# Decode attention with all eight heads in one score tile: zero-padded queries, one bias product and one transpose of probabilities per page

### Which function is being tuned?

```python
k_past = cache_k[page_table].reshape(nb, -1, N_ATT_HEADS, HEAD_DIM)
v_past = cache_v[page_table].reshape(nb, -1, N_ATT_HEADS, HEAD_DIM)
lf_past = cache_logf[page_table].reshape(nb, -1, N_ATT_HEADS).astype(jnp.float32)
...
decay_past = jnp.transpose(lax.cumsum(lf_past, axis=1, reverse=True) - lf_past, (0, 2, 1))
s_past = (jnp.einsum('bqhd,bkhd->bhqk', q, k_past).astype(jnp.float32) * SCALE
          + decay_past[:, :, None, :] + f_new[:, :, :, None])
s_new = (jnp.einsum('bqhd,bkhd->bhqk', q, k).astype(jnp.float32) * SCALE
         + f_new[:, :, :, None] - f_new[:, :, None, :])
...
p = jax.nn.softmax(jnp.concatenate([s_past, s_new], axis=-1), axis=-1).astype(v.dtype)
out = (jnp.einsum('bhqk,bkhd->bqhd', p[..., :past], v_past)
       + jnp.einsum('bhqk,bkhd->bqhd', p[..., past:], v))
```

### What was edited?

The queries of every head are laid into a padded tile `qz` of 16 columns: eight hold the queries, the other eight are zero, the first eight for heads 0 to 3 and the last eight for heads 4 to 7. So heads j and j+4 add into the same 16 rows of one bank without disturbing each other. The high and low parts of the bias lie in rows 0 to 7 and 32 to 39 of one operand `dhl`, and `sel` has 40 rows. There is one bank per group, used in turn, one copy, one maximum, one exponential, one transpose of probabilities per page. The products of keys and of values keep their number; those of values have 16 columns of probabilities each, of which half the rows of the result are not used, and the last copy picks the right ones. GpSimd now clears `sel`, `qz` and `draw`, VectorE lays the queries into `qz` ahead of its first evacuation of keys, and the bias rows are read from memory twice.

```diff
-        sc = [at(f"sc{i}", [P, 2, PAST + NQ], W0 + 81920 + 16448 * i) for i in range(2)]
+        sc = [at(f"sc{i}", [P, PAST + NQ], W0 + 81920 + 8224 * i) for i in range(2)]
+        qz = at("qz", [P, H, NB, 2 * NQ], W0 + 98368)
         DZ = W0 + 114816
-        PT = [at(f"PT{i}", [P, 2, 4, NQ], DZ + 256 * i) for i in range(4)]
-        sel = at("sel", [H, 2, P], DZ + 1024, F32R)
+        PT = [at(f"PT{i}", [P, 4, 2 * NQ], DZ + 256 * i) for i in range(4)]
+        sel = at("sel", [40, P], DZ + 1024, F32R)
...
-        draw = at("draw", [H, PAST], R0 + 34816)
-        dhi = at("dhi", [H, PAST], R0 + 43008, F32R)
-        dlo = at("dlo", [H, PAST], R0 + 51200, F32R)
+        mxs = at("mxs", [P, KG + 1], DZ + 3104)
+        nmx = at("nmx", [P, 2], DZ + 3168)
+        lsum = at("lsum", [P, 2], DZ + 3200)
+        rec = at("rec", [P, 1], DZ + 3232)
+        draw = at("draw", [40, PAST], R0 + 34816)
+        dhl = at("dhl", [40, PAST], R0 + 43008, F32R)
...
+            e.wait_ge(S("d_lo"), 1)
+            own(nc.gpsimd.memset(sel[:, :].bitcast(F32), 0.0))
+            for r in (0, 32):
                 own(nc.gpsimd.tensor_copy(
-                    sel[:, half, :].rearrange("h (j x) -> h j x", j=4),
-                    ident[0:H, 4 * half:4 * half + 4].unsqueeze(2).to_broadcast([H, 4, 32])))
+                    sel[r:r + H, :].rearrange("h (j x) -> h j x", j=4)[:, :, 0:2 * NQ].rearrange(
+                        "h j (a q) -> h j a q", a=2),
+                    ident[r:r + H, r:r + H].rearrange("h (a j) -> h j a", a=2).unsqueeze(3).to_broadcast(
+                        [H, 4, 2, NQ])))
+            nc.gpsimd.memset(qz[:, :, :, :], 0.0).then_inc(S("qz0"), 1)
...
-            e.dma_start(draw[:, :].rearrange("h (k s) -> h k s", k=PAGES),
-                        d_d[b * PAGES:b * PAGES + PAGES].rearrange("k h s -> h k s")).then_inc(S("d_in"), 16)
-            e.wait_ge(S("d_in"), 16 * b + 16)
+            else:
+                nc.gpsimd.memset(draw[:, :], 0.0).then_inc(S("draw0"), 1)
+                e.wait_ge(S("draw0"), B("draw0") + 1)
+            for r in (0, 32):
+                e.dma_start(draw[r:r + H, :].rearrange("h (k s) -> h k s", k=PAGES),
+                            d_d[b * PAGES:b * PAGES + PAGES].rearrange("k h s -> h k s")).then_inc(S("d_in"), 16)
+            e.wait_ge(S("d_in"), 32 * b + 32)
             if b:
                 e.wait_ge(S("s_done"), B("s_done") + KG * b)
-            own(nc.gpsimd.tensor_copy(dhi[:, :], draw[:, :]))
-            nc.gpsimd.tensor_tensor(dlo[:, :], draw[:, :], dhi[:, :].bitcast(F32), ALU.subtract).then_inc(
+            own(nc.gpsimd.tensor_copy(dhl[:, :], draw[:, :]))
+            lo = slice(32, 32 + H)
+            nc.gpsimd.tensor_tensor(dhl[lo, :], draw[lo, :], dhl[lo, :].bitcast(F32), ALU.subtract).then_inc(
                 S("d_lo"), 1)
...
-                if i:
-                    e.wait_ge(S("s_cp"), B("s_cp") + 2 * i)
+                if i >= 2:
+                    e.wait_ge(S("s_cp"), B("s_cp") + i - 1)
                 e.wait_ge(S("d_lo"), b + 1)
+                e.wait_ge(S("qz"), B("qz") + 2)
                 cols = slice(i % KG * 512, i % KG * 512 + 512)
-                for half in range(2):
-                    acc = ps[3 + half]
-                    nc.tensor.matmul(acc[:, :], sel[:, half, :], dhi[:, cols], start=True, stop=False)
-                    nc.tensor.matmul(acc[:, :], sel[:, half, :], dlo[:, cols], start=False, stop=True)
-                    for j in range(4):
-                        h = 4 * half + j
-                        mm = nc.tensor.matmul(acc[32 * j:32 * j + NQ, :], qTs[:, h, b * NQ:b * NQ + NQ],
-                                              KT[i % 2][:, h, :], start=False, stop=True, skip_group_check=True)
+                acc = ps[3 + i % 2]
+                nc.tensor.matmul(acc[:, :], sel[:, :], dhl[:, cols], start=True, stop=True)
+                for h in range(H):
+                    j = h % 4
+                    mm = nc.tensor.matmul(acc[32 * j:32 * j + 2 * NQ, :], qz[:, h, b, :], KT[i % 2][:, h, :],
+                                          start=False, stop=True, skip_group_check=True)
                 mm.then_inc(S("s_done"), 1)
...
             def values(b, xs):
-                e.wait_ge(S("exp"), B("exp") + 2 * b + 2)
+                e.wait_ge(S("exp"), B("exp") + b + 1)
...
-                    for half in range(2):
-                        c = half * P
-                        mm = nc.tensor.transpose(ps[PTB[m % 2]][0:rows, c:c + P], sc[b % 2][:, half, k * P:k * P + rows],
-                                                 ident[:, :])
-                    mm.then_inc(S("pt_t"), 1)
+                    nc.tensor.transpose(ps[PTB[m % 2]][0:rows, 0:P], sc[b % 2][:, k * P:k * P + rows],
+                                        ident[:, :]).then_inc(S("pt_t"), 1)
...
-                            mm = nc.tensor.matmul(ps[2][32 * j:32 * j + NQ, half * P:half * P + P],
-                                                  PT[m % 4][0:rows, half, j, :],
+                            mm = nc.tensor.matmul(ps[2][32 * j:32 * j + 2 * NQ, half * P:half * P + P],
+                                                  PT[m % 4][0:rows, j, :],
...
-                for half in range(2):
-                    nc.scalar.activation(sc[b % 2][:, half, i % KG * 512:i % KG * 512 + 512],
-                                         ps[3 + half][:, :], ACT.Copy).then_inc(S("s_cp"), 1)
+                nc.scalar.activation(sc[b % 2][:, i % KG * 512:i % KG * 512 + 512], ps[3 + i % 2][:, :],
+                                     ACT.Copy).then_inc(S("s_cp"), 1)
                 if i % KG == KG - 1:
-                    e.wait_ge(S("s_cp"), B("s_cp") + 2 * i + 2)
+                    e.wait_ge(S("s_cp"), B("s_cp") + i + 1)
                     e.wait_ge(S("mx"), B("mx") + b + 1)
-                    for half in range(2):
-                        nc.scalar.activation(sc[b % 2][:, half, :], sc[b % 2][:, half, :], ACT.Exp,
-                                             bias=nmx[:, b % 2, half:half + 1],
-                                             accum_out=lsum[:, b % 2, half:half + 1]).then_inc(S("exp"), 1)
+                    nc.scalar.activation(sc[b % 2][:, :], sc[b % 2][:, :], ACT.Exp, bias=nmx[:, b % 2:b % 2 + 1],
+                                         accum_out=lsum[:, b % 2:b % 2 + 1]).then_inc(S("exp"), 1)
...
+            e.wait_ge(S("qz0"), B("qz0") + 1)
+            for half in range(2):
+                hs4 = slice(4 * half, 4 * half + 4)
+                V.tensor_copy(qz[:, hs4, :, NQ * half:NQ * half + NQ], qTs[:, hs4, :].rearrange(
+                    "p h (b q) -> p h b q", q=NQ)).then_inc(S("qz"), 1)
...
-                    V.tensor_copy(PT[m % 4][0:rows, :, :, :].rearrange("p a j q -> p (a j) q"),
-                                  ps[PTB[m % 2]][0:rows, 0:256].rearrange(
-                                      "p (a x) -> p a x", x=32)[:, :, 0:NQ]).then_inc(S("pt_ev"), 1)
-                own(V.reciprocal(rec[:, :], lsum[:, b % 2, :]))
+                    V.tensor_copy(PT[m % 4][0:rows, :, :], ps[PTB[m % 2]][0:rows, 0:P].rearrange(
+                        "p (j x) -> p j x", x=32)[:, :, 0:2 * NQ]).then_inc(S("pt_ev"), 1)
...
-                V.tensor_copy(mixO[:, :, b * NQ:b * NQ + NQ],
-                              ps[7][:, 0:256].rearrange("p (a x) -> p a x", x=32)[:, :, 0:NQ]).then_inc(S("o_ev"), 1)
+                for half in range(2):
+                    ins = V.tensor_copy(mixO[:, 4 * half:4 * half + 4, b * NQ:b * NQ + NQ],
+                                        ps[7][:, half * P:half * P + P].rearrange("p (j x) -> p j x", x=32)[
+                                            :, :, NQ * half:NQ * half + NQ])
+                ins.then_inc(S("o_ev"), 1)
...
-                V.tensor_reduce(mxs[:, :, i % KG], sc[b % 2][:, :, i % KG * 512:i % KG * 512 + 512], AX.X,
+                V.tensor_reduce(mxs[:, i % KG:i % KG + 1], sc[b % 2][:, i % KG * 512:i % KG * 512 + 512], AX.X,
                                 ALU.max).then_inc(S("s_mx"), 1)
```

More of the change, by code:

```diff
@@ L146, in program @@
                   "r_lo": ("s_acc", 16), "r_sq": ("S_ev", 16), "y_row": ("y_acc", 16), "y_out": ("gelu", 16),
-                  "y_acc2": ("glu", 16)}
+                  "y_acc2": ("glu", 16), "qz0": ("gain", 1), "qz": ("powers", 1), "draw0": ("bb", 1)}
         sems = {}
@@ L1444, in d_pool @@
+            nc.gpsimd.memset(qz[:, :, :, :], 0.0).then_inc(S("qz0"), 1)
             own(nc.gpsimd.memset(outO[:, 0, :], 0.0))
-            cw = outO[:, 0, 0:32].rearrange("p (j t) -> p j t", j=4)
+            cw = outO[:, 0, 0:64].rearrange("p (j a t) -> p j a t", j=4, a=2)
             own(nc.gpsimd.affine_select(out=cw, in_=cw, compare_op=ALU.is_ge, fill=NEG, base=0,
-                                        pattern=[[-32, 4], [-1, NQ]], channel_multiplier=1))
-            own(nc.gpsimd.affine_select(out=cw, in_=cw, compare_op=ALU.is_ge, fill=0.0, base=31,
```

(47 more changed lines are left out.)

### What did one profiled run look like?

One profiled execution on the slowest core, in us unless ns is written; L12 is line 12 of the kernel. 1 busy time (PEld: TensorE's weight loads), 2 busy tenths in 40 slices (PEclk: granted clock), 3 DMA queues, 4 the chain that ended last, 5 costly groups with the idle time before them and its releaser, 6 DMA issues.

```text
span 3505.6 us, 41129 instructions
## 1 busy us (share of the span) xinstructions
PE 3123.8 (89%) x16681; PEld 2337.0 (67%) x16681; DVE 1405.2 (40%) x2246; ACT 838.2 (24%) x1206; POOL 344.6 (10%) x277
## 2 busy tenths in 40 slices
PE   5899999775568998879949999999999999999986
PEld 1466666533455555558838888888888888888865
DVE  2522112354723333334453344434334443433468
ACT  1311111122213322321252122222212222221220
POOL 1100000151001101020021000000000000000020
PEclk8999999856758998989969999999999999999998
DMA  8766667502236888863322322222232222222251
GB/s 297 222 201 198 198 195 230 157 4 21 45 77 236 283 322 308 296 223 98 119 75 75 90 84 79 84 84 80 77 90 84 80 83 84 82 75 90 84 168 66
DMA packets 239824, 477.68 MB, mean 136 GB/s; under 512 B 47603, under 2 KB 58083, under 8 KB 237899
## 3 DMA queue, kind: packets, MB, share of 16 engines
q1 hardware_dynamic: 230452, 439.57, 40.5%
q0 software_dynamic: 9184, 35.49, 3.4%
HBM read 453.61 MB, written 21.37 MB: 135 GB/s over the span
## 4 chain that ended last, share of the span: by engine, by line
PE 79%; DVE 10%; DMA 4%; ACT 3%; issue 2%; SPq 1%; POOL 0%; DVEq 0%; ACTq 0%
PE ps L293 9%; PE ps L295 9%; PE ps L294 9%; PE ps L298 8%; PE ps L300 8%; PE ps L299 8%; PE ps L302 4%; PE ps L303 4%; PE ps L1489 2%; PE ps L1555 2%; PE ps L1507 2%; PE ps L571 2%; DMA adr<-in_w_ada 1%; PE ps L1540 1%; ACT sc L1607 1%
## 5 line engine op out<-in xcount | busy, mean ns | idle before, releaser
L265 DVE TENSOR_TENSOR wlo<-raw,whi 128x1024 fp32r<-128x1024 f32 x344 | 431.8, 1257 | 970.7 <-ACT whi L260 970.7
L260 ACT ACTIVATE whi<-raw 128x1024 fp32r<-128x1024 f32 x344 | 362.9, 1056 | 1249.3 <-PE ps L303 1176.8
L293 PE MATMUL ps<-xhi,whi 128*128 128x512 f32 x1408 | 554.7, 394 | 13.7 <-DVE kT L2413 4.5
L295 PE MATMUL ps<-xhi,wlo 128*128 128x512 f32 x1408 | 549.2, 390 | 0.0
L294 PE MATMUL ps<-xlo,whi 128*128 128x512 f32 x1408 | 548.9, 390 | 0.0
L298 PE MATMUL ps<-whi,rhi 128*128 128x512 f32 x960 | 376.6, 392 | 17.3 <-DVE rsm L2215 15.7
L300 PE MATMUL ps<-wlo,rhi 128*128 128x512 f32 x960 | 374.7, 390 | 0.0
L299 PE MATMUL ps<-whi,rlo 128*128 128x512 f32 x960 | 374.5, 390 | 0.0
L293 PEld LDWEIGHTS ps<-xhi,whi 128*128 128x128 f32 x1408 | 265.0, 188 | 93.4 <-issue 37.4
L295 PEld LDWEIGHTS ps<-xhi,wlo 128*128 128x128 f32 x1408 | 264.9, 188 | 56.1
L294 PEld LDWEIGHTS ps<-xlo,whi 128*128 128x128 f32 x1408 | 265.2, 188 | 53.6
(11 more groups left out here) (496 smaller groups left out, 3759.8 us busy)
## 6 DMA issues: line engine op xcount, KB each, us to landing
adr<-in_w_ada SPq DMA_DIRECT2D x159, 512.0 KB, 6.0
pg<-in_cache_k SPq DMA_DIRECT2D x128, 512.0 KB, 6.2
pg<-in_cache_v SPq DMA_DIRECT2D x128, 512.0 KB, 5.0
raw<-in_w_up SPq DMA_DIRECT2D x128, 512.0 KB, 3.7
raw<-in_w_down SPq DMA_DIRECT2D x128, 512.0 KB, 3.9
raw<-in_w_in SPq DMA_DIRECT2D x64, 512.0 KB, 5.8
raw<-in_w_ada SPq DMA_DIRECT2D x33, 512.0 KB, 7.0
raw<-in_w_o SPq DMA_DIRECT2D x32, 512.0 KB, 5.3
```

What stands on the lines that cost most here:

```text
L260: nc.scalar.activation(whi[gl % NW][:, :, :], raw[gl % NR][:, :, :], ACT.Copy).then_inc(S("w_hi"), 1)
L265: nc.vector.tensor_tensor(wlo[gl % NW][:, :, :], raw[gl % NR][:, :, :], whi[gl % NW][:, :, :].bitcast(F32), ALU.subtract).then_inc(S("w_lo ...
L293: nc.tensor.matmul(acc[:, :], hw[:, k2, n], hi[:, k, :], start=st, stop=False)
L295: mm = nc.tensor.matmul(acc[:, :], lw[:, k2, n], hi[:, k, :], start=False, stop=en)
```

### How long did it take before?

| what | us |
|---|---|
| time, median of 3 runs | 3492.55 (3484.78 to 3501.42) |
| the profiled execution's own time | 3507.43 |
| its span in the profile | 3505.6 |
| PE busy in the span | 3123.8 (89%) |
| DVE busy in the span | 1405.2 (40%) |
| ACT busy in the span | 838.2 (24%) |
| key pages turned on PE, L1489, x1024 | 140.6, idle before 27.5 |

### Did it help?

New time over old: 0.9851, so faster.

| | before | after |
|---|---|---|
| time, median | 3491.03 us (3484.78 to 3501.42, 4 runs) | 3441.53 us (3439.5 to 3447.01, 4 runs) |
| ratio | 1 | 0.9851, 95% interval 0.983 to 0.9871 |
| profiled execution, span | 3507.43, 3505.6 | 3441.05, 3439.1 |
| decode stage, first key transpose to last output copy | 1081.35 to 1526.0, 444.7 | 1077.44 to 1461.2, 383.8 |

The kernel is 49.5 us faster by the medians. The two profiled executions differ by more, 66.5 us, since that of before lay 16 us above its median; so their rows show where the time went, and the medians how much. All but 5.6 us of the difference of the spans lies in the decode stage.

The account below looks back on a forecast made before the run. TensorE was taken to bound the decode stage, then page loads after the change. Savings of 45 (middle sequences), 16 (first two) and perhaps 4 us (last values), against about 3 at the start and some low clock, gave about 60: 3432 us, range 3402 to 3462.

Parts of the forecast that it names:

- The group: Per group of four key pages: 1.0 us less of TensorE plus a 0.71 us evacuation wait gone; four groups give 6.8 us per sequence.
- Bias and scores: Per group of four pages, two pairs of bias products of 0.66 us each become one of about 0.33: 1.0 us less.
- The values: In each of 17 value pages one of two probability transposes goes, 0.185 us each: 3.1 us per sequence.
- The waiting at the end of a sequence: At each sequence's end, about 1 us less of waiting.
- TensorE alone: Time of one sequence if only TensorE set the pace after the change: 42 us.
- a sequence bound by loads: One sequence reads 16.8 MB: 44 us at 382 GB/s, 45 to 46 expected with a ring of 12 pages covering both phases.
- The early sequences: The first two sequences, which read keys only, save about 8 us each, 16 together.
- The last values: The last values, bound by loads, save perhaps 4 us.
- The start: About 3 us lost at the start for clearing and filling the padded queries.
- The six middle sequences: The six sequences in the middle save about 7.5 us each, 45 together.
- The sequence before: Before the change one sequence takes 53 us: 20 us working off values plus 33 us turning and scoring keys.
- The strongest case against a gain: Loads hold no more than 317 GB/s, saved time becomes page waits, clock falls: about 3500 us; chance of slower 0.01.

### Why was the prediction right, and where its sum was off?

**Direction, mechanism and range held.** The forecast was 3432 us, 3402 to 3462: TensorE sets the pace of the decode stage, the change relieves it, then the page loads take over. Measured were 3441.53 us, 49.5 less than before, where 60 less were forecast. The main cause of the gain is TensorE's shorter path through one group of four key pages, 7.85 us before and 5.90 after. Two kernels that load only half of each page show that this path was the limit and that the loads then took over: with half pages the change is worth 78 us by the medians (3489.84 to 3411.75), 72 by the ratios, in place of 49.5, while the kernel before gains only 9 us (1 to 18) from them.

**The group: forecast 1.7 us less, measured 1.95.** Bias and scores went from 3.28 to 2.26 us, the forecast 1.0. The transposes of keys had been broken by a wait of 0.71 us for VectorE's evacuation; without the break they went from 4.57 to 3.64 us, a little more than the wait. That the wait is a cost by itself was shown: in the kernel before, a maximum over half of the heads, with every matrix product kept, made it 18 us faster (12 to 24) and the wait 0.17 us. That the bias products count is read from the rows; no run took them out alone.

**The values: forecast 3.1 us less per sequence, 17 times 0.185, measured 1.8.** A single transpose of probabilities in front of the products costs 0.26 us and not half of the pair's 0.37, so a page saved 0.10 to 0.11 us. It did not matter: with a second transpose per page put back into the changed kernel it took 3435.63 us, no more than without, and its waits for pages were 18.2 us in place of 32.4. The waiting at the end of a sequence was forecast to fall by 1 us; TensorE's wait for VectorE ahead of the first probability transpose fell from 1.9 to 1.3. TensorE alone was forecast to need 42 us; with half pages a sequence took 42.6.

**The step that failed: a sequence bound by loads was put at 45 to 46 us and took 48.8.** The forecast took the byte rate of the best window, 382 GB/s, for the whole sequence, which gives 44 us, and added 1 to 2. The loads ran at 339 to 356 GB/s with the DMA engines busy throughout. Nearly all of the gap of 3 us is the small reads of bias rows, 64 KB each, which the change doubles: for about 6 us behind them the DMA engines move 191 to 215 GB/s in place of 406. With these reads left out after the first sequence a sequence took 45.8 us and the kernel 3424.82, 16.7 us less; with one of the two left, as before the change, 46.8 us, but 3438.34 in all, which can't be told from 3441.53. So of the 3.0 us the second read costs about 2.0 by the traces alone. It was said ahead of the forecast that the bias rows are read twice, but the sum had no term for it and gave no reason: 64 KB against 16.8 MB. The Trainium skill, DMA: Bandwidth & Descriptors, section Queues, rings and completion order, says that each DMA engine serves the queues in turn, packet by packet, so such reads and the page loads can meet in the same engines. The trace agrees in part: the rate falls while the share stays near 1.0, but the reads' own packets took only 9.8% of the engines' time in those 6 us, and the packets of the page loads each took about twice as long as in the next 6 us (0.28 against 0.15 us, our estimate from the packets and shares of the two stretches). What makes them longer stays open.

**The early sequences: 8 us each were forecast for the first two.** The second gave more, 42.0 to 27.8 us. There no values hide the exponential, and one exponential over 2056 columns in place of two cut TensorE's wait for ScalarE's evacuation. PE's timeline, before and then after:

```profile
1127.07 3.67 PE L1489 MATMUL ps<-ident,pg 128*128 128x128 f32 x16 [6.06 <-ACT KT L1593]
```

```profile
1116.61 1.97 PE L1500 MATMUL ps<-ident,pg 128*128 128x128 f32 x16 [3.43 <-ACT KT L1599]
```

The same sixteen transposes also ran at the higher clock behind the shorter wait, 1.97 against 3.67 us. With half pages the same sequence went from 39.6 to 29.4 us, so a part of the 14.2 us is that one execution of the kernel before, whose granted clock was 0.50 from 1125 to 1135 us. The first sequence gave 3.5 us, since a new wait of 3.05 us for its second group of pages stands in it. The last values gave 1.4 us, where 4 were forecast.

**The start: 3 us were forecast for clearing and filling the padded queries, and no such cost shows.** TensorE's first key transposes do not read the queries and wait for a page, before and then after:

```profile
1081.35 10.03 PE L1489 MATMUL ps<-ident,pg 128*128 128x128 f32 x64 [3.19 <-DMA pg<-in_cache_k]
```

```profile
1077.44 8.91 PE L1500 MATMUL ps<-ident,pg 128*128 128x128 f32 x64 [4.12 <-DMA pg<-in_cache_k]
```

VectorE had filled the queries and stood idle for 2.39 us before its first evacuation of keys.

**The sum was near because its errors cancel, and its base was high.** Between the two profiled executions the decode stage became 60.9 us shorter, close to the 60 of the forecast, but not by its terms. The six middle sequences gave 42 and not 45: five of them 5.9 us each, and the last scored one, from 53.6 to 41.1 us, 12.5. The first two gave 17.7 and not 16, the last values 2.6 less than forecast, and the 3 us of the start were not spent. The sequence before was put at 53 us, from two stretches of an execution of 3507.43 us; the middle sequences of that execution take 54.6. It lies 16 us above the median, with a lower clock in places, and about this much of the 66.5 us between the two profiled executions is missing from the 49.5 between the medians. With half pages and a higher clock the kernel before took 52.2 us a sequence and 3489.84 in all. No execution of it at its median was profiled, so how the 49.5 us divide among the steps stays open.

**The strongest case against a gain did not come.** It was that the loads hold no more than the 317 GB/s of before over a whole sequence, and that every microsecond saved turns into a wait for a page. They held 339 to 356 over the middle sequences. Its mechanism did set in, with 32.4 us of waits for pages and a low clock behind them, but the waits took back only a part of the gain, some 20 to 30 us by the kernels with half pages.

What stays open is where the last 13 us between the kernel without bias reads (3424.82) and that with half pages (3411.75) go: bytes alone, or the ring of 12 pages. The depth of the ring was not tried. Nor was another place for the bias rows, or other pieces than the 512 bytes in which they are read. The Trainium skill, SBUF — State Buffer, section Door 1: The DMA port swizzle, says that partitions 0 to 3 share a port with 32 to 35, and 4 to 7 with 36 to 39, which would send both reads through the same two ports of sixteen; no run here shows it.

### What carries over to other kernels?

Read the pace of a stage from the wait that ends last in one period, and when the change shortens it, ask which row comes next and at what sustained rate, not at the rate of its best window. Count a small read by what it does to the large loads beside it, not by its bytes: 64 KB twice per 16.8 MB cost 3 us of 49 here. Before a profiled execution becomes the base of a sum, compare its own time with the median.

### What did the runs show of the hardware?

- Two reads of 64 KB in pieces of 512 bytes, issued by GpSimd, pulled what the DMA engines move beside page loads from 406 to between 191 and 215 GB/s for 6 us, at a DMA share of 0.93 to 1.10. One read pulled it to 254 and 342 GB/s for 4 us. The reads' own packets took 9.8% of the engines' time in the 6 us; those of the page loads took about 0.28 us each, against 0.15 in the next 6 us (estimates from the queue rows). A busy share of 1.0 does not mean the full byte rate: whole sequences ran at 356 and at 384 GB/s with it.
- Without the small reads, page loads of 512 KB to 128 partitions ran at 385 to 399 GB/s in the five 2 us windows from 1244 to 1254 us, and at 357 to 379 GB/s over whole sequences. Other windows of the same trace were lower, down to 277 GB/s at a share of 0.93 from 1238 to 1240 us, so these reads are not the only thing that slows the loads.
- Products of 16 stationary columns took no longer than those of 8: eight heads of 512 columns take 1.84 us from start to next start, where each half took 0.98 before, so the zero padding cost TensorE nothing.
- The same 32 transposes behind the same wait of 0.32 us took 5.38 us in the profile of the kernel before, at a granted clock of 0.68, and 3.71 in that of the same kernel with half pages, at 1.00. Over 19 runs of the kernel before, the shortest had a mean granted clock of 0.933 and the longest 0.920, so the clock goes with a part of the scatter of its times.
